# Eight cores, six programs in place of four, and another order of the branches that pick them

### What is the reference?

```python
proj = x @ w_in                      # q/k/v/forget | GLA q/k/v/gate/decay | branch gates
oa = fox_mixer(qa, ka, va, logf, fox_past)       # 8 heads x 64; frame t looks at all s <= t
ob, S_fin = gla_mixer(qb, kb, vb, la, gla_S0)    # a state over all frames before
merged = sigmoid(ga) * (oa @ w_a_out) + sigmoid(gb) * (gated_norm(ob) @ w_b_out)
x1 = layer_norm(ALPHA * x + merged @ w_o)
up = x1 @ w_up                                   # then a causal convolution of width 3
x2 = layer_norm(ALPHA * x1 + (val * gelu(gate)) @ w_down)
y = layer_norm(ALPHA * x2 + (p @ w_pl) * sigmoid(x2 @ w_plg))
```

### What was edited?

Cores 2, 3 and 4 get programs of their own, with 2 fewer, 2 fewer and 1 fewer tiles of past than the shared one had (3, 3 and 4 in place of 5); cores 2 and 3 have a separate copy each. The programs of cores 0, 1, 5, 6 and 7 keep their shapes. The nest of conditions has another shape: core 7 took the first arm of both conditions, and now takes the second arm of the outermost one, which is placed last. The four programs stood in the order core 7, core 6, cores 2 to 5, cores 0 and 1; the six stand in the order of the cores.

```diff
-LAST, FEW, MID, FIRST = Form(7, 0), Form(6, 0), Form(5, 1), Form(1, 2)
-FORM = [FIRST, FIRST, MID, MID, MID, MID, FEW, LAST]
+FIRST = Form(1, 2)
+FORM = [FIRST, FIRST, Form(3, 1), Form(3, 1), Form(4, 1), Form(5, 1), Form(6, 0), Form(7, 0)]
...
         begin(nc, sem, sb, ps, x_early, args[0], args[3])
         core = nc.partition_id()
-        with nc.If(core >= 6):
-            with nc.If(core >= 7):
-                build(nc, LAST, "last_", sem, base, sb, ps, x_early, *args)
+
+        def part(i):
+            build(nc, FORM[i], f"part{i}_", sem, base, sb, ps, x_early, *args)
+
+        with nc.If(core < 7):
+            with nc.If(core < 4):
+                with nc.If(core < 2):
+                    part(0)
+                with nc.Else():
+                    with nc.If(core < 3):
+                        part(2)
+                    with nc.Else():
+                        part(3)
             with nc.Else():
-                build(nc, FEW, "few_", sem, base, sb, ps, x_early, *args)
+                with nc.If(core < 5):
+                    part(4)
+                with nc.Else():
+                    with nc.If(core < 6):
+                        part(5)
+                    with nc.Else():
+                        part(6)
         with nc.Else():
-            with nc.If(core >= 2):
-                build(nc, MID, "mid_", sem, base, sb, ps, x_early, *args)
-            with nc.Else():
-                build(nc, FIRST, "first_", sem, base, sb, ps, x_early, *args)
+            part(7)
```

### What did one profiled run look like?

The page is one execution under the profiler, slowest core; times in us unless marked ns, Lnnn a source line. Parts: engine busy times, 40 slices in busy tenths (PEclk is TensorE's granted clock), DMA queues, the critical chain, the costliest instruction groups (busy, mean ns, idle before and its releaser), DMA issues.

```text
span 513.2 us, 9638 instructions; the slowest of 8 cores (475.9 to 513.2 us)
## 1 busy us (share of the span) xinstructions
PE 495.6 (97%) x3920; PEld 458.5 (89%) x3920; DVE 249.5 (49%) x595; ACT 197.1 (38%) x375; POOL 43.7 (9%) x103
## 2 busy tenths in 40 slices
PE   8999999999999999999999999999999999999980
PEld 4789999997889988788998999999999999999980
DVE  1532613446203777768574515324777666400473
ACT  2463637984307564445433545002400000000553
POOL 0000000000000102000000200001232322201011
PEclk9999999999999999999999999999999999999996
DMA  7981111112336521225575667887699998888821
GB/s 193 277 291 30 40 64 42 42 42 83 107 99 172 171 86 65 83 86 161 144 212 181 212 202 208 290 304 265 206 284 314 317 303 294 305 292 294 281 82 47
DMA packets 26147, 91.99 MB, mean 179 GB/s; under 512 B 3040, under 2 KB 3816, under 8 KB 25968
## 3 DMA queue, kind: packets, MB, share of 16 engines
q1 hardware_dynamic: 26096, 91.31, 56.4%
HBM read 89.68 MB, written 1.63 MB: 178 GB/s over the span
## 4 chain that ended last, share of the span: by engine, by line
PE 87%; DVE 5%; ACT 3%; SPq 2%; DMA 1%; issue 1%; POOL 0%; ACTq 0%; DVEq 0%; POOLq 0%
PE ps L674 34%; PE ps L661 8%; PE ps L662 8%; PE ps L663 8%; PE ps L1158 8%; PE ps L789 2%; PE ps L790 2%; PE ps L791 2%; PE ps L888 2%; PE ps L911 2%; DMA last_x_raw_raw<-xall 1%; SPq L2318 1%; PE ps L965 1%; DVE sb L1572 1%; PE ps L855 1%
## 5 line engine op out<-in xcount | busy, mean ns | idle before, releaser
L674 PE MATMUL ps<-sb 128*128 128x130 f32 (+3 forms) x1696 | 197.1, 275 | 0.1
L674 PEld LDWEIGHTS ps<-sb 128*128 128x128 f32 x1696 | 193.0, 190 | 2.6 <-issue 1.4
L1572 DVE SCALAR_TENSOR_TENSOR sb<-sb 128x128 f32<-128x128 f32 (+3 forms) x178 | 56.5, 371 | 42.4 <-ACT sb L1283 39.4
L1277 ACT ACTIVATE sb<-ps 128x130 f32<-128x130 f32 (+4 forms) x98 | 34.6, 371 | 79.1 <-PE ps L663 26.1
L661 PE MATMUL ps<-last_xp_hi_r,last_ring_hi_r 128*128 128x342 f32 x180 | 58.6, 326 | 1.0 <-DVE last_xp_lo_r L1575 1.0
L662 PE MATMUL ps<-last_xp_lo_r,last_ring_hi_r 128*128 128x342 f32 x180 | 57.5, 319 | 0.0
L663 PE MATMUL ps<-last_xp_hi_r,last_ring_lo_r 128*128 128x342 f32 x180 | 57.4, 319 | 0.0
L1575 DVE TENSOR_TENSOR last_ring_lo_r<-sb,last_ring_hi_r 128x1024 fp32r<-128x1024 f32 (+2 forms) x32 | 37.2, 1180 | 32.4 <-ACT last_ring_hi_r L1277 30.8
L1277 ACT ACTIVATE last_ring_hi_r<-sb 128x1024 fp32r<-128x1024 f32 (+2 forms) x32 | 32.5, 1020 | 18.3 <-PE ps L791 9.7
L1158 PE MATMUL ps<-sb 128*128 128x128 f32 x352 | 39.5, 275 | 0.0
L1158 PEld LDWEIGHTS ps<-sb 128*128 128x128 f32 x352 | 39.4, 192 | 0.0
(11 more groups left out here) (195 smaller groups left out, 655.2 us busy)
## 6 DMA issues: line engine op xcount, KB each, us to landing
sb<-wts SPq DMA_DIRECT2D x151, 512.0 KB, 5.0
sb<-xnat SPq DMA_DIRECT2D x8, 448.0 KB, 3.5
last_x_raw_raw<-xall SPq DMA_DIRECT2D x5, 513.0 KB, 10.3
x_early<-xall SPq DMA_DIRECT2D x3, 513.0 KB, 6.9
sb<-params SPq DMA_DIRECT2D x1, 1258.5 KB, 16.4
sb<-xown SPq DMA_DIRECT2D x1, 520.0 KB, 18.2
sb<-wts SPq DMA_DIRECT2D x2, 256.0 KB, 6.3
o_st<-sb SPq DMA_DIRECT2D x1, 512.0 KB
```

The lines of the kernel that those rows point to most:

```text
L674: ins = mm(out, w[:, k0 + k, :], x[:, k, :], start=(k == 0), stop=(k == nk - 1))
L1277: return act.activation(out, in_, ACT.Copy, scale=scale)
L1572: return dve.scalar_tensor_tensor(out=out, in0=in0, scalar=scalar, in1=in1, op0=op0, op1=op1)
```

### How fast was the old version?

| what | value |
|---|---|
| median of 3 runs | 514.28 us |
| the profiled execution: its time, its span | 514.95 us, 513.2 us |
| span and granted clock, core 0 | 475.9 us, 0.955 |
| core 1 | 480.8 us, 0.948 |
| core 2 | 501.4 us, 0.986 |
| core 3 | 501.7 us, 0.987 |
| core 4 | 503.0 us, 0.981 |
| core 5 | 502.5 us, 0.984 |
| core 6 | 495.4 us, 0.984 |
| core 7 | 513.2 us, 0.992 |
| core 7: TensorE busy | 495.6 us, 97% of the span |
| core 7: TensorE busy from 20 to 40 us | 20.00 us |

### What was predicted before the run?

The prediction took core 7, the slowest core at 513.2 us of span, to set the time. A later start of +6.5 us and an earlier end of -4.1 us sum to +2.4 us: forecast 516.7 us, range 512.7 to 520.0 us.

### Faster or slower?

Run time went up by 0.56%.

The changed kernel takes 517.31 us (median of 20 runs, 514.55 to 519.44) against 514.22 us; the ratio is 1.0056, with a 95% interval of 1.0043 to 1.0068. It is slower by some 3 us, or 0.6%.

A forecast was written before the change was run, and what follows sets the result against it.

The forecast's parts named there:

- The slowest core sets the time: Whole kernel: core 7 ends last at 513.2 us, core 4 next at 503.0 us; shortening cores 2 to 4 changes nothing.
- The jump makes core 7 late by 6.5 us: Core 7's start: first products end 7.5 us late at half clock, less the vanished pause; lag about 6.5 us.
- The jump costs TensorE about 5 us: Ahead of core 7's first products: about 5 us of TensorE idleness, as on core 5, with the granted clock falling to 0.50.
- The strongest way to the other side: Core 7's start: code arrives during warm-up products, clock stays 1.00, lag 3 us, time 513.2 us; no separate chance given.
- Being the last arm gives back 4.1 us at the end: Core 7's end: 6.4 us from last store's data to span end becomes 2.25 us, as on core 1; about 4.1 us back.
- Cores 5 and 6, behind one or two jumps more, stay under 510 us: Starts of cores 5 and 6: one or two added jumps each, at about 5 us, leave both under 510 us.
- The sum is these two terms: Core 7's start and end together: +6.5 - 4.1 = +2.4 us, with no other cost counted.
- The forecast of the two parts apart: Place of core 7's program alone: 517.1 us; six programs without the move: 514.2 or 514.3 us.

### Why was the prediction right in size, and which step failed?

The forecast was 516.7 us and the time is 517.31 us. (The runs told of below were made on three chips, on which the kernel before took 514.4, 537.1 and 534.5 us; where none is named, on the first.) In the profiled execution, what slows the kernel is the late start of core 7, whose program is now reached by a jump: +7.0 us, of which an earlier end gives back 4.2 us, so that its span goes from 513.2 to 515.9 us. That is what the two traces show. Undoing it was not shown to help: with the six programs kept and core 7's back in the first place, the kernel took 1.0071 times the time of before, in another make-up.

- *The slowest core sets the time, so the tiles that cores 2 to 4 lose bring nothing.* Right. Their spans fell by 23 to 40 us and core 7 still ended last.
- *The jump makes core 7 late by 6.5 us.* Right in kind, 0.5 us too small. It is 5.33 us until its first products, and 2.94 us because they ran at a granted clock of 0.50 (the 1.2 GHz level) until 19.5 us, after TensorE had been idle for 6.25 us, less a pause of 1.03 us that went away. That makes 7.2 us, of which 7.0 us are found at 29 us and still at 298 us. The prediction's own terms give 7.3 us: begun at 13.2 us, with half of the 6.7 us of products at half speed, they end at 23.3 us and not at its 22.5 us; they ended at 23.22 us. Eight warm-up products in place of four kept the clock at 1.00 through the wait, and core 7's median span fell from 515.2 to 513.4 us.
- *The jump costs TensorE about 5 us.* The size was right and the picture behind it incomplete. It is not a price of the branch counted from where TensorE meets it: with four more products ahead of it the code was there no later (first products at 12.40 us against 13.56 us). The runs fit a wait for code that comes in through the DMA engines that also carry the early loads: with three of the five loads moved behind the branch, on the second chip, ScalarE's first instruction, which waits for no data, came at 8.35 us and TensorE's first products at 10.85 us, against 10.77 and 13.91 us on the same chip. The Trainium skill, page "Runtime: NRT & Kernel Launch", section "Instruction fetch mechanics", says that the sequencer prefetches its code in order and that a taken branch out of the fetched pages has to wait for a DMA. By that rule the trace agrees: core 7 shows packets on its instruction queues from 10 to 14 us now and none in the first 20 us before.
- *The strongest way to the other side: the code arrives while the warm-up products still run and the clock stays at 1.00.* It did not: TensorE was idle for 6.25 us ahead of its first products and its clock fell to 0.50.
- *Being the last arm gives back 4.1 us at the end.* Right: 2.2 us from the last ScalarE group to the end of the span in place of 6.4 us. With a jump behind the program as well as ahead of it the distance was 6.7 us, and core 7's median span 520.1 us.
- *Cores 5 and 6, behind one or two jumps more, stay under 510 us.* Right: 509.0 and 504.5 us. Their first products came 6.5 and 11.5 us later than before.
- *The sum is these two terms, and nothing else of the change acts.* This is the step that failed. The two terms do fill the difference between the two traces, but the other half of the change is not free by itself. The six programs (seven, counted by arms) with core 7 first, so with neither term, should have taken 514.2 us and took 1.0071 times the kernel before: 1.1 us of waits for weights that the old kernel did not have, 2.6 us in all on core 7's median span, and 1 us more between its span and the time. The six programs inside the old nest, on the third chip, cost 2.0 us (a ratio of 1.0037), with core 7's span only 0.35 us longer. And the two terms alone, with the four old programs, cost nothing that could be measured (ratios of 0.9990 and 1.0005), where +2.8 us had been expected; but that was on the second and third chip, where the changed kernel was not run, and on the second core 7 began late without a jump as well (first products at 10.47 us), so that the jump cost it 3.5 us and not 7.0 us.
- *The forecast of the two parts apart* gave the place all and the six programs nothing. For the six programs it was wrong. For the place it is open on the first chip, where the one try, four programs with core 7 last, fell to a granted clock of 0.81 and took 533.34 us. In the changed kernel core 7, late by 7 us, met no wait for weights, and the time stood 2.1 us above its span as before, so what the six programs cost elsewhere did not appear there.

What stays open: why the place alone is free on the third chip too, where the start was late by 7.2 us in the two traces at hand; what makes the time stand 2.1 to 5.6 us above core 7's span when six programs are built and core 7's isn't the last of them (four programs: 1.6 to 2.7 us); why an early core 7 waits for weights beside lighter neighbours; and why, on the second chip, it began late without a jump.

### What carries over to other kernels?

Where each core picks its program by branches, the core that ends last should be asked two questions in the profile: how long its engines sit idle between the shared beginning and their first own instruction, and how long the span runs on after its last result; here a jump ahead cost 5.5 us and a jump behind 4.9 us on the median span of the slowest core. Work that keeps TensorE busy until its code arrives saves the half-speed stretch; four more products did not delay the code here. And before one of two parts of a change is blamed for the sum, run each alone, and the sum beside them on the same chip: here the parts did not add up, but they had been measured on three chips.

### What did the runs show of the hardware that had not been expected?

Four programs with core 7's moved last, on the first chip: cores 6 and 7 began their dense products within 0.3 us of each other and fell together from a granted clock of 1.00 to 0.81, where they stayed until 184 us. All four runs of that kernel took 533.0 to 534.8 us; it cost core 7 some 16 us (a span of 531.2 us, and 515.2 us for the changed kernel). In the changed kernel core 6 began its first products only at 24.63 us, when core 7 had been in its three-pass products since 23.22 us, and core 7 kept 1.00. A common start is not needed for 0.81, though: with core 6's program placed first, cores 6 and 7 began their first products 5.8 us apart on the second chip, and cores 4 to 7 all stood at 0.81 from 26 to 35 us. What decides how long it lasts was not found. The Trainium skill, page "TensorE: Matmul & The Clock Gate", section "Seeing it yourself", tells of a peak-current limit that takes the whole die to 13/16 of the clock. The level agrees (0.81). The reach agrees with the trace of the second chip and not with that of the first, where cores 4 and 5, on the same die, had 1.00 from 100 to 260 us.

Each further jump ahead of a program cost about as much as the first. In the changed kernel TensorE's first products began at 14.19 us on core 4 (one jump), 19.80 us on core 5 (two) and 24.63 us on core 6 (three), though core 6 moved nothing but instructions from 12 to 20 us.
